# Expert weights in 2 MB transfers of 16 KB runs, in a ring of ten 2 MB slots instead of 21 of 1 MB

## The diff under test

Two neighbouring chunks become one transfer of 2 MB, into one slot of 16 KB per partition. A partition's run in HBM is 16 KB, for the two chunks of a pair are neighbours there. The ring has ten such slots, 20 MB. TensorE, VectorE and GpSimd do what they did; a wait for a chunk is now a wait for its pair, and a slot is free when both of its halves have been used. At most two pairs are under way. The issues during the stage before follow other signals, as the slots lie in other places.

```diff
--- before.py
+++ after.py
@@ -1923,28 +1923,20 @@
         def load(s):
             if s >= CHUNKS:
 
-                sp.wait_ge(k.expert_loaded[s - CHUNKS], 16)
-            load_expert_chunk(k, a, sp, s // CHUNKS, s % CHUNKS, s // CHUNKS)
-
-        for s in range(4):
-            load(s)
+                sp.wait_ge(k.expert_loaded[(s - CHUNKS) // 2], 16)
+            load_expert_pair(k, a, sp, s // CHUNKS, s % CHUNKS, s // CHUNKS)
+
+        load(0)
         load_chunks(k, sp, keys[-1])
         sp.wait_ge(k.groups_done, k.last_group[k.chunk_no[keys[-1]]])
-        for s in range(4, 16):
+        for s in range(2, 16, 2):
             load(s)
-        for t in range(2):
-            sp.wait_ge(routing.spilled[t], 16)
-        sp.wait_ge(routing.scaled, 2)
+        sp.wait_ge(routing.stored, 16 * NT)
         load(16)
-        sp.wait_ge(routing.parted, NT)
-        load(17)
-        sp.wait_ge(routing.stored, 16 * NT)
-        for s in (18, 19):
-            load(s)
-        for t in range(2, NT):
+        for t in range(NT):
             sp.wait_ge(routing.spilled[t], 16)
         sp.wait_ge(routing.gates_listed, 1)
-        load(20)
+        load(18)
 
     split_gemm_stage(k, "out1", jobs, banks=3, turns=5, tails=tails, loads=loads)
 
@@ -2284,18 +2276,18 @@
 
 
 CHUNKS, UPS = 12, 8
-LENT = 21
+LENT = 20
 CYCLE = LENT // math.gcd(CHUNKS, LENT)
 
 
-def load_expert_chunk(k, a, sp, e, c, r):
-
-    dst = k.expert_chunk(c, r)
+def load_expert_pair(k, a, sp, e, c, r):
+
+    dst = k.expert_pair(c, r)
     if c < UPS:
-        src = a["exp_w_up"][0].rearrange("e (p k) n -> e p k n", p=P)[bass.ds(e, 1), :, c, :]
+        src = a["exp_w_up"][0].rearrange("e (p i k) n -> e p i (k n)", p=P, k=2)[bass.ds(e, 1), :, c // 2, :]
     else:
-        src = a["exp_w_down"][0].rearrange("e (p k h) n -> e p k (h n)", p=P, h=2)[bass.ds(e, 1), :, c - UPS, :]
-    sp.dma_start(dst, src.rearrange("e p n -> (e p) n")).then_inc(k.expert_loaded[c], 16)
+        src = a["exp_w_down"][0].rearrange("e (p i k) n -> e p i (k n)", p=P, k=4)[bass.ds(e, 1), :, (c - UPS) // 2, :]
+    sp.dma_start(dst, src.rearrange("e p n -> (e p) n")).then_inc(k.expert_loaded[c // 2], 16)
 
 
 def expert_stage(k, a, h2_dram, x_dram):
@@ -2315,7 +2307,7 @@
         def ps(s):
             return ctx.enter_context(nc.psum_tensor(f"moe_{s}", [P, COL], F32))
 
-        chunk = [[k.expert_chunk(c, r) for c in range(CHUNKS)] for r in range(CYCLE)]
+        chunk = [[k.expert_pair(c - c % 2, r)[:, c % 2 * (SLOT // 2):(c % 2 + 1) * (SLOT // 2)] for c in range(CHUNKS)] for r in range(CYCLE)]
         loaded = k.expert_loaded
 
         work = k.mod[:, 0:2, :].rearrange("p a (b n) -> p (a b) n", n=2 * P)
@@ -2363,12 +2355,12 @@
         def _(sp):
             def load(e, r, c0=0):
                 begin, end = first_block(sp, e - 1), first_block(sp, e)
-                for c in range(c0, CHUNKS):
+                for c in range(c0, CHUNKS, 2):
                     if c == LENT - CHUNKS:
 
                         sp.wait_ge(bias_spread, e * 2)
                         load_bias(sp, e)
-                    old = (c + CHUNKS - LENT) % CHUNKS
+                    old = (c + 1 + CHUNKS - LENT) % CHUNKS
                     last = begin if c < LENT - CHUNKS else end
                     if old < UPS:
                         sp.wait_ge(up_done, last * UPS + (old + 1))
@@ -2376,9 +2368,9 @@
                         sp.wait_ge(down_done, last * DOWNS + (old - UPS + 1))
                     sp.sem_inc(chunk_free, 1)
 
-                    ahead = (c - 4) % CHUNKS
+                    ahead = (c - 4) % CHUNKS // 2
                     sp.wait_ge(loaded[ahead], e * 16 + (16 if c >= 4 else 0))
-                    load_expert_chunk(k, a, sp, e, c, r % CYCLE)
+                    load_expert_pair(k, a, sp, e, c, r % CYCLE)
 
             load(1, 1, LENT - CHUNKS)
             with sp.Fori(0, NE // CYCLE) as i:
@@ -2445,14 +2437,14 @@
         @block.tensor
         def _(pe):
             def up_chunk(e, r, c):
-                pe.wait_ge(loaded[c], e * 16 + 16)
+                pe.wait_ge(loaded[c // 2], e * 16 + 16)
                 w = chunk[r][c].rearrange("p (s q n) -> p q s n", s=2, q=PARTS)
                 for q in range(PARTS):
                     mm = nc.tensor.matmul(up[quarter[q], :], rowsT[:, c, :], w[:, q], start=(c == 0), stop=(c == UPS - 1))
                 mm.then_inc(up_done, 1)
 
             def down_chunk(e, r, c):
-                pe.wait_ge(loaded[c], e * 16 + 16)
+                pe.wait_ge(loaded[c // 2], e * 16 + 16)
                 at = c - UPS
                 w = chunk[r][c].rearrange("p (h n) -> p h n", h=2)
                 for h in range(2):
@@ -3240,17 +3232,14 @@
             self.small += [(t[:, i], src) for i, src in enumerate(sources)]
         return t
 
-    def expert_chunk(self, c, r):
-
-        n, half = (CHUNKS * r + c) % LENT, SLOT // 2
-        x = self.x[:].rearrange("p t d -> p (t d)")
+    def expert_pair(self, c, r):
+
+        n, x = (CHUNKS * r + c) % LENT // 2, self.x[:].rearrange("p t d -> p (t d)")
         first = self.chunk_no[("in2", 0, 0)] % SLOTS
-        second, third = (first + 1) % SLOTS, (first + 2) % SLOTS
-        homes = [(self.ring, 2 * second + 1), (self.ring, 2 * third + 1)] + [(self.expert_w1, i) for i in (0, 1)]
-        homes += [(self.ring, 2 * second), (self.ring, 2 * third), (self.ring, 2 * first + 1), (self.ring, 2 * first)]
-        homes += [(self.expert_w2, i) for i in range(8)] + [(x, 0)] + [(self.expert_w1, i) for i in (2, 3, 4)] + [(x, 1)]
-        home, i = homes[n]
-        return home[:, i * half:(i + 1) * half]
+        homes = [(self.expert_w1, 0)] + [(self.ring, (first + i) % SLOTS * SLOT) for i in (1, 2, 0)]
+        homes += [(self.expert_w2, i * SLOT) for i in range(4)] + [(self.expert_w1, 3 * SLOT // 2), (x, 0)]
+        home, at = homes[n]
+        return home[:, at:at + SLOT]
 
     def constant(self, name):
         src = self.a[f"const_{name}"]
@@ -3344,7 +3333,7 @@
             k.row_place = k.sb("row_place", [P, LISTS], I32)
             k.first = k.sb("first_block", [1, NE + 2], I32)
             k.row_gate = k.sb("row_gate", [P, 1 + LISTS])
-            k.expert_loaded = [nc.alloc_semaphore(f"expert_loaded{c}") for c in range(CHUNKS)]
+            k.expert_loaded = [nc.alloc_semaphore(f"expert_loaded{c}") for c in range(CHUNKS // 2)]
             k.split_no = {}
             part1(k, a, mod_dram, h2_dram, x_dram)
             with nc.sbuf_tensor("expert_room", [P, k.expert_words], F32):
```

## The program it belongs to

```python
def moe(h, router_w, router_b, w_up, b_up, w_down, b_down):
    ...
    top_vals, top_idx = lax.top_k(logits, TOP_K)
    gates = jax.nn.softmax(top_vals, axis=-1)
    ...
    def expert_block(args):
        e, xb = args
        hu = xb @ w_up[e] + b_up[e]
        g = jnp.minimum(hu[:, :D_FF], SWIGLU_LIMIT)
        lin = jnp.clip(hu[:, D_FF:], -SWIGLU_LIMIT, SWIGLU_LIMIT)
        glu = g * jax.nn.sigmoid(SWIGLU_ALPHA * g)
        return ((lin + 1.0) * glu) @ w_down[e] + b_down[e]

    y_rows = lax.map(expert_block, (blk_expert, x_rows)).reshape(n_rows, d)
    y = jax.ops.segment_sum(y_rows * row_gate[:, None].astype(y_rows.dtype), row_tok, num_segments=t + 1)[:t]
    return y.reshape(bsz, s, d)
```

## Baseline

| what | value |
|---|---|
| time, median of 3 | 2848.13 us |
| the profiled execution: time, span | 2848.45 us, 2846.6 us |
| mean granted TensorE clock, whole span | 0.959 |
| PE busy, whole span | 2630.3 us (92%) |
| q1 (the queue of the weights), whole span | 155,952 packets, 555.05 MB, 49.8% of 16 engines |
| loads of 1 MB in 640 to 1460 us | 288, in total 302 MB; 10.4 to 10.8 us from issue to landing (medians) |
| PE and its weight loads waiting for expert weights, 640 to 1460 us | 164 us, of it at most 3.0 us at a time |
| SyncE waiting for TensorE to free a slot, 640 to 1460 us | 33.4 us in 14 waits |
| GpSimd waiting for its scatter to land, 640 to 1460 us | 203.9 us in 55 waits, longest 6.1 us |
| VectorE waiting for a gather, 640 to 1460 us | 60.2 us in 23 waits |

### One profiled run, no edit

One profiled execution on the slowest core, in us unless ns is written; L12 is line 12 of the kernel. 1 busy time (PEld: TensorE's weight loads), 2 busy tenths in 40 slices (PEclk: granted clock), 3 DMA queues, 4 the chain that ended last, 5 costly groups with the idle time before them and its releaser, 6 DMA issues. The chain is left out here.

```text
span 2846.6 us, 56037 instructions
## 1 busy us (share of the span) xinstructions
PE 2630.3 (92%) x21625; PEld 1809.7 (64%) x21626; DVE 1335.3 (47%) x2744; ACT 725.9 (25%) x1514; POOL 340.8 (12%) x449
## 2 busy tenths in 40 slices
PE   6988979899988889998969999999999999999998
PEld 6977864344333324443448687888888678788887
DVE  3246644344443334443445675543335566544333
ACT  4235420000000000000022455432233255433222
POOL 4120002222222222222211000000000000000000
PEclk8998989999999989999989999999999999999999
DMA  7363168999999999899953200232223300122221
GB/s 227 90 215 98 75 280 351 411 408 397 412 404 399 413 415 395 341 410 414 397 181 111 89 1 9 89 110 105 89 89 100 110 31 1 43 105 105 89 90 59
DMA packets 176885, 580.55 MB, mean 204 GB/s; under 512 B 30066, under 2 KB 65682, under 8 KB 127512
## 3 DMA queue, kind: packets, MB, share of 16 engines
q1 hardware_dynamic: 155952, 555.05, 49.8%
q0 software_dynamic: 18352, 18.09, 3.1%
q10 hardware_dynamic: 2360, 4.29, 0.4%
HBM read 565.67 MB, written 17.45 MB: 205 GB/s over the span
## 5 line engine op out<-in xcount | busy, mean ns | idle before, releaser
L2451 PE MATMUL moe_up<-expert_w,mod 128*32 128x512 f32 x3200 | 396.8, 621 | 61.6 <-DMA expert_w<-in_exp_w_up 33.6
L2451 PEld LDWEIGHTS moe_up<-expert_w,mod 128*32 128x32 f32 x3200 | 113.4, 113 | 297.5 <-issue 209.6
L2515 ACT ACTIVATE mod<-mod 128x256 f32<-128x256 f32 x85 | 35.4, 417 | 990.6 <-DVE mod L2548 990.6
L2451 PE MATMUL moe_up<-ring,mod 128*32 128x512 f32 x1784 | 226.0, 628 | 35.1 <-DMA ring<-in_exp_w_up 21.7
L415 ACT ACTIVATE feed_w<-ring 128x1024 fp32r<-128x1024 f32 (+1 forms) x160 | 154.2, 1039 | 260.8 <-PE feed_bank L363 260.8
L2460 PE MATMUL moe_down<-expert_w,mod 128*32 128x256 f32 x3568 | 215.2, 384 | 1.7 <-DVE mod L2559 1.7
L361 PE MATMUL feed_bank<-feed_w,mlp_u_hi 128*128 128x512 f32 x512 | 199.4, 389 | 0.0
L363 PE MATMUL feed_bank<-feed_w,mlp_u_lo 128*128 128x512 f32 x512 | 199.2, 389 | 0.0
L362 PE MATMUL feed_bank<-feed_w,mlp_u_hi 128*128 128x512 f32 x512 | 199.2, 389 | 0.0
L2460 PEld LDWEIGHTS moe_down<-expert_w,mod 128*32 128x32 f32 x3568 | 131.8, 112 | 96.5 <-issue 41.4
L424 DVE TENSOR_TENSOR feed_w<-ring,feed_w 128x1024 fp32r<-128x1024 f32 (+1 forms) x160 | 185.5, 1221 | 13.8 <-ACT feed_w L415 13.5
(11 more groups left out here) (530 smaller groups left out, 5034.6 us busy)
## 6 DMA issues: line engine op xcount, KB each, us to landing
expert_w<-in_exp_w_up SPq DMA_DIRECT2D x153, 1024.0 KB, 10.7
expert_w<-in_exp_w_down SPq DMA_DIRECT2D x83, 1024.0 KB, 10.5
ring<-in_exp_w_up SPq DMA_DIRECT2D x80, 1024.0 KB, 10.6
ring<-in_w_ff SPq DMA_DIRECT2D x32, 2048.0 KB, 8.8
ring<-in_exp_w_down SPq DMA_DIRECT2D x32, 1024.0 KB, 10.4
ring<-in_ada_w SPq DMA_DIRECT2D x12, 2048.0 KB, 11.8
x<-in_exp_w_up SPq DMA_DIRECT2D x23, 1024.0 KB, 10.8
x<-in_exp_w_down SPq DMA_DIRECT2D x13, 1024.0 KB, 10.8
```

Source lines behind the costliest of these rows:

```text
L2451: mm = nc.tensor.matmul(up[quarter[q], :], rowsT[:, c, :], w[:, q], start=(c == 0), stop=(c == UPS - 1))
L2515: nc.scalar.activation(sig, gate, ACT.Sigmoid, scale=ALPHA).then_inc(sig_ready, 1)
```

## Forecast, written ahead of the run

The prediction took DMA transfers to bound the expert stage, with TensorE close behind. From 2848 us it took off 18 for fewer packets and added 9 for the smaller, paired ring: 2839 us, range 2822 to 2860.

## Timing with the edit

The kernel now needs 1.2% more time.

The changed kernel takes 2882.58 us (median of 4 runs, 2878.49 to 2888.24) against 2847.91 us beside it: a ratio of 1.0116, 95% interval 1.0091 to 1.0140, some 33 us slower. The profiled execution took 2888.24 us, with a span of 2886.4 us, against 2848.45 us for the profiled execution of the kernel before. From the first up matmul to the last down matmul the expert stage took 1032.6 us before (417.0 to 1449.6) and 1063.9 us after (420.4 to 1484.3): 31 of the 40 us between these two executions lie there. The mean granted TensorE clock is 0.959 in both (0.95 and 0.96 in 640 to 1440 us), so the clock is not what made the difference.

A forecast was written before the change was run, and what follows sets the result against it.

The forecast's parts named there:

- Transfers set the pace, TensorE close behind: Expert stage, 417 to 1441 us: DMA engines busy at 405 to 412 GB/s; TensorE takes 10.2 us per block.
- A packet has 21 ns of fixed cost: Expert-stage weight packets: 21 ns fixed, 16 KB in 602 ns against 622, at most 30 us, 18 counted.
- Its line: 8 KB packets at 311 ns (expert stage) and 2 KB at 93 ns, extended to 16 KB: 602 ns.
- Its 70 ns for a small packet: Expert stage: some 70 ns of engine time for each of 6,877 small packets, giving 311 ns per 8 KB packet.
- The smaller, coarser ring: Expert-stage ring 1 MB smaller, pairs loaded and freed whole, another 1 MB: 5 to 10 us back, 9 in the sum.
- the two stalls: Ring goes from full to empty, seen twice in the expert stage; 5 us each time.
- The other side: Expert stage: scatter lands 2.4 to 5 us later, block chain passes 10.2 us, 2860 us; slower by over 0.2%: 0.30.

## Review

### Why the prediction was wrong

The forecast was 2839 us in a range of 2822 to 2860, faster more likely than not; the kernel takes 2882.58 us. **The main cause of the loss is double, and both parts lie in the expert stage. Weight packets of 16 KB make each block's scatter land 2.2 us later (11.09 us in place of 8.86), and VectorE must wait for it: with runs of 8 KB put back alone, 15 of the 33 us came back. The ring of 20 MB with paired slots makes the other 18 us, measured with runs of 8 KB: it runs full at a place where the ring of 21 did not, and 12 of the 18 us were there with single slots of 1 MB as well.** The saving that was to pay for them does not show. Two steps of the prediction failed: it put 18 us on a fixed cost of packets, and it left the slower scatter out of its sum.

- *Transfers set the pace, TensorE close behind.* Right for the kernel before: a DMA share of 1.02 and 408 GB/s over 480 to 1120 us. But a third limit stood just behind: the single output buffer. A scatter must land before VectorE may write the next output. With a landing of 8.86 us and some 1.4 us from there to the next scatter the chain took 10.3 us, beside TensorE's 10.2 us for a block.
- *A packet has 21 ns of fixed cost; 16 KB runs save 3.3%, of which 18 us count.* This step failed, and with it the sign. In a saturated stretch, 480 to 560 us, the weight queue used 38.4 engine-us per MB with 8 KB packets and 38.1 with 16 KB, and the core moved 412 and 413 GB/s. Over 480 to 1120 us a packet of 8 KB took 314 ns on average and one of 16 KB 627, where the prediction had 602. Its line was drawn through 2 KB packets of another stage, with the engines at a fifth of their time, and 8 KB packets of a full queue, two different conditions, and then prolonged to twice its length. (Its 70 ns for a small packet were 28 ns in the trace; that alone moves the fixed part only from 21 to 19 ns.) The term was 18 us; by these figures the longer packets spare 0.3% to 0.8% of the engines' time, 3 to 7 us of the 928, and no gain in GB/s comes of it. The Trainium skill, "DMA: Bandwidth & Descriptors", section "Measured (HBM→SBUF, 128 partitions, SWDGE, issued from GpSimd)", lists 341 GB/s for a transfer of 1 MB and 425 for one of 16 MB. The traces here, of transfers issued from SyncE, do not show such a step from 1 MB to 2 MB: with up to four of 1 MB or two of 2 MB under way the core moved 412 and 413 GB/s.
- *The smaller, coarser ring gives back 5 to 10 us.* Right in kind, too small: the sum had 9 us, and 18 were measured. Slots of 2 MB filled by two transfers with 8 KB runs took 2868.83 us, 0.62% or 18 us over the kernel before. 20 slots of single megabytes took 2856.53 us, 0.43% or 12 us (0.20% to 0.66%); that is the missing megabyte, with the other places and issue order that come with it. The prediction counted the two stalls that the old trace shows; a third one appeared at 560 to 640 us, where the ring of 21 had 407 GB/s and the ring of 20 had 375, about 6 us of transfers. What the pairs add, 5 us by the ratios, is within the intervals.
- *The other side: the scatter lands 2.4 to 5 us later, the chain passes 10.2 us, 2860 us.* The mechanism was right and came true, the landing just under its range and the time 22 us over: landing 2.2 us later, 12.6 us from one scatter to the next, VectorE's wait for its output buffer from 15.6 to 263.6 us (640 to 1440 us). With the runs of 8 KB put back alone, and the slots, pairs and bytes under way kept, the landing is 8.92 us again and the ratio falls from 1.0116 to 1.0062. The price was about 15 us. The step that failed was to keep it as an alternative and not add it to the sum, though the trace of the kernel before has a chain of 10.3 us with no slack against TensorE's 10.2.
- With what was measured the sum is 2848 + 18 (ring and pairs) + 15 (scatter, with what the longer packets spare already in it) = 2881 us, beside 2882.58. It closes by construction, as the 15 us are what the 18 leave of the loss; what stands by itself is that the one edit to the packets split it so. The split holds for this order. At 12.5 us a block the chain alone would need 85 times 12.5, 1062 us (an estimate), as long as the stage took with both causes (1063.9 us). So long packets beside the old ring might cost more than 15 us, and the ring beside long packets less than 18. That kernel was not run.

The delay has a simple size. A scatter of 128 rows over 16 engines is 8 packets per engine; if each waits behind one weight packet, and that packet lasts 311 ns longer, the landing comes 2.5 us later (an estimate from the 311 ns of an 8 KB packet); measured were 2.2. With half the rows, 4 packets per engine, the estimate is 1.24 us between long and short weight packets; measured were 8.74 and 7.47 us, 1.27 apart.
That the blocks are held by the length of this chain, and not by the step at which VectorE waits, was shown by putting the turn of the hidden rows ahead of the wait for the output buffer: 2891.25 us, nothing gained, and 12.51 us from scatter to scatter. With half of each block's output left out of the scatter the changed kernel gained 1.44% and the kernel before 0.91%; the excess of 0.53%, 15 us, fits, with an interval nearly as wide as itself.

### What to carry to other kernels

When a queue of small packets shares the DMA engines with a stream of large ones, a longer packet of the stream can be a longer wait for every small packet: here it was packets per engine times the added packet time, within 0.3 us. Add it to the sum whenever something waits for the small transfer and the chain has less slack than that. Take the cost of a packet from saturated stretches alone: here twice the length cost twice the time, and longer runs brought nothing. And a ring that just avoids a stall can be worth more than its size over the bandwidth (here 12 us, with a megabyte at 2.6 us): look for stretches where it was nearly full, not only for those where it was.

### What the runs showed of the hardware

- Packets of 8 KB and 16 KB from HBM cost the engines the same per byte within 1% (38.4 and 38.1 engine-us per MB; 412 and 413 GB/s).
- The landing of an indirect, adding DMA of 128 rows of 1 KB follows the packet length of the stream beside it: 8.86, 8.92, 8.93 and 9.02 us beside packets of 8 KB in four kernels, 11.09 and 11.10 us beside 16 KB in two. With 64 rows it was 7.47 us beside 8 KB and 8.74 us beside 16 KB.
- Rows that such a DMA drops (the padding of a block) still send a packet: the 85 scatters of 128 rows are 8,192 packets of 1 KB and 2,688 of 8 bytes in the trace of the kernel before.
- Leaving out half of the scatter sped up the kernel before by 0.91%, 26 us, though VectorE waited for it only 21.5 us in the whole stage. The queue's share of the engines fell from 7.4% to 4.9% of 1020 us, 25.5 us, and in 480 to 1120 us the core moved 414 GB/s in place of 408. Which part of the 26 us is traffic and which is shorter waits was not tried.
